# A mixture-of-experts layer: the loop's weight loads split over SyncE's and ScalarE's DMA queues

**Profile.** How to read it: one execution, slowest core, us unless ns; L and a number is a source line. 1 busy time by engine, 2 the same in 40 slices (tenths; PEclk the granted TensorE clock), 3 DMA queues, 4 the chain that set the end, 5 groups by cost and what they waited for, 6 DMA issues and landing times.

```text
span 1056.9 us, 11867 instructions
## 1 busy us (share of the span) xinstructions
PE 966.2 (91%) x4791; PEld 421.7 (40%) x4791; DVE 248.6 (24%) x482; ACT 141.8 (13%) x213; POOL 12.8 (1%) x20
## 2 busy tenths in 40 slices
PE   6979999999999998999899998989999998989995
PEld 4956634343434342433334342423324342424331
DVE  4352521222222121212131211211131312212113
ACT  4340311010101010010101010100001010100102
POOL 0030000000000000000000000000000000000000
PEclk9999899999999999999999999999999999999998
DMA  9983099999999999999999999999999999999993
GB/s 377 408 324 110 26 376 422 425 428 428 427 428 429 427 431 427 428 428 428 428 429 428 427 430 428 430 428 427 430 427 430 428 428 428 428 429 428 427 427 148
DMA packets 32761, 419.96 MB, mean 397 GB/s; under 512 B 4596, under 2 KB 5128, under 8 KB 7112
## 3 DMA queue, kind: packets, MB, share of 16 engines
q1 hardware_dynamic: 32704, 419.71, 94.1%
q10 hardware_dynamic: 40, 0.01, 0.0%
HBM read 418.66 MB, written 1.05 MB: 397 GB/s over the span
## 4 chain that ended last, share of the span: by engine, by line
PE 52%; DMA 43%; DVE 2%; ACT 2%; issue 1%; SPq 0%; ACTq 0%; DVEq 0%
PE ps L824 49%; DMA raw<-in_w_down 39%; DMA raw<-in_w_gu 3%; PE ps L1045 2%; ACT xT L495 1%; DMA cst<-in_consts 1%; ACT pr L444 0%; PE ps L1089 0%; PE ps L931 0%; DVE sm L608 0%; DVE mxs L613 0%; DVE wsp L585 0%; ACT junk L412 0%; DVE outs L815 0%; ACT wsp L421 0%
## 5 line engine op out<-in xcount | busy, mean ns | idle before, releaser
L824 PE MATMUL ps<-raw,xT 128*64 128x512 f32 x2048 | 458.6, 596 | 23.9 <-DMA raw<-in_w_gu 23.9
L824 PEld LDWEIGHTS ps<-raw,xT 128*64 128x64 f32 x2048 | 140.6, 137 | 321.8 <-issue 262.3
L824 PE MATMUL ps<-raw,actT 128*64 128x512 f32 x1024 | 233.4, 597 | 25.1 <-DMA raw<-in_w_down 25.1
L759 DVE TENSOR_TENSOR biased<-ps,biasT 128x1024 f32<-128x1024 f32 x32 | 39.2, 1225 | 555.0 <-PE ps L1045 555.0
L824 PEld LDWEIGHTS ps<-raw,actT 128*64 128x64 f32 x1024 | 72.2, 136 | 161.9 <-issue 147.3
L502 ACT ACTIVATE gu<-ps 128x1024 f32<-128x1024 f32 x32 | 32.7, 1023 | 525.9 <-PE ps L824 525.9
L776 DVE TENSOR_TENSOR acc<-ps,acc 128x512 f32<-128x512 f32 x64 | 41.2, 685 | 133.9 <-PE ps L824 133.9
L824 PE MATMUL ps<-ysc,dispT 64*128 64x512 f32 x272 | 67.8, 615 | 0.8 <-DVE ysc L806 0.8
L824 PEld LDWEIGHTS ps<-disp,h 128*128 128x128 f32 x512 | 63.3, 201 | 12.9 <-issue 12.2
L824 PE MATMUL ps<-disp,h 128*128 128x128 f32 x512 | 66.4, 290 | 0.3 <-DVE disp L720 0.3
L1045 PE MATMUL ps<-cst,gu 128*128 128x128 f32 x256 | 39.4, 297 | 12.7 <-ACT xT L495 11.4
(11 more groups left out here) (141 smaller groups left out, 335.7 us busy)
## 6 DMA issues: line engine op xcount, KB each, us to landing
raw<-in_w_gu SPq DMA_DIRECT2D x128, 2048.0 KB, 32.6
raw<-in_w_down SPq DMA_DIRECT2D x64, 2048.0 KB, 34.8
win<-in_w_in SPq DMA_DIRECT2D x8, 1024.0 KB, 15.2
wout<-in_w_out SPq DMA_DIRECT2D x1, 4096.0 KB, 32.5
acc<-in_x SPq DMA_DIRECT2D x2, 512.0 KB, 3.8
out<-outs SPq DMA_DIRECT2D x2, 512.0 KB, 3.1
gffn<-in_g_ffn SPq DMA_DIRECT2D x1, 512.0 KB, 3.6
gfin<-in_g_final SPq DMA_DIRECT2D x1, 512.0 KB, 3.3
```

The costliest lines, as they stand in the source:

```text
L759: dve.tensor_tensor(biased[:].rearrange("p m x s -> p (m x) s"), turned, bc(biasT[:, :, bass.ds(e, 1)], P, 2 * DC, SLOTS), ALU.add).then_i ...
L824: return pe.matmul(out_, lhsT, rhs, start=start, stop=stop, skip_group_check=shared)
```

**Starting point.**

| | before |
|---|---|
| median of 3 runs (lowest to highest) | 1058.81 us (1057.21 to 1059.02) |
| the profiled execution, its time / its span | 1058.68 us / 1056.9 us |
| TensorE busy | 966.2 us, 91% |
| ScalarE busy | 141.8 us, 13% |
| SyncE's DMA queue (q1) | 419.71 MB, 94.1% of 16 engines' span |
| ScalarE's DMA queue (q10) | 0.01 MB, 0.0% |
| idle of TensorE's matmuls that ended with a `raw` load | 23.9 us (`w_gu`) and 25.1 us (`w_down`) |
| chain that ended last | PE 52%, DMA 43% |

**Computes.**

```python
for e in range(N_EXPERTS):                      # 32
    gu = jnp.dot(t, w_gu[e]) + b_gu[e]          # w_gu[e]: 1024 x 2048
    gate = jnp.minimum(gu[:, :D_EXPERT], SWIGLU_LIMIT)
    lin = jnp.clip(gu[:, D_EXPERT:], -SWIGLU_LIMIT, SWIGLU_LIMIT)
    act = gate * jax.nn.sigmoid(SWIGLU_ALPHA * gate) * (lin + 1.0)
    y = jnp.dot(act, w_down[e]) + b_down[e]     # w_down[e]: 1024 x 1024
    out = out + combine[:, e:e + 1] * y
```

**Change tried.** The unit number k within a pair decides who issues its load: even ones are issued by SyncE at the same waits as before, odd ones by ScalarE at points of its own instruction stream. ScalarE has one new wait, at the head of each iteration; its other issues stand behind waits that were there. ScalarE's loop now covers two pairs for each turn, because the buffer's number must be a constant. The 8 units loaded ahead of the loop stay with SyncE.

```diff
+        def start_load(engine, e, first, s):
+            dst = raw[:, s].rearrange("p r n -> p (r n)")
...
+            engine.dma_start(dst, src).then_inc(raw_loaded[s], 16)
+
+        def start_unit(engine, i, half, k, last):
+            a, nxt = pair_of(i) * 2, pair_of(i + 1) * 2
+            s = buffer(half, k)
+            if k < GU_U + DN_U:
+                start_load(engine, a, k, s)
...
+            else:
+                start_load(engine, nxt + 1, k - ITER_U, s)
...
             def iteration(j, half, last):
                 i = j * 2 + half
...
-                for k in range(EARLY, ITER_U + (0 if last else EARLY)):
...
-                    sp.wait_ge(unit_used, i * ITER_U + PRE_U + at_ - RAW + 1)
...
+                for k in (4, 6) if last else (4, 6, 8, 10, 12, 14):
+                    sp.wait_ge(unit_used, i * ITER_U + PRE_U + k - RAW + 1)
+                    start_unit(sp, i, half, k, last)
...
             sigmoid(0)
...
-            def iteration(i, last):
+            def iteration(j, half, last):
+                i = act.snap(j * 2 + half)
+                act.wait_ge(unit_used, used(i, 0))
+                start_unit(act, i, half, 5, last)
+                start_unit(act, i, half, 7, last)
                 gu_copy(i * 2 + 1, 1, used(i, GU_U))
                 if not last:
+                    start_unit(act, i, half, 9, last)
+                    start_unit(act, i, half, 11, last)
                     gather_copy(0, i * 2 + 3)
                     gather_copy(1, i * 2 + 4)
                 sigmoid(i * 2 + 1)
                 y_copy(i, 0, used(i, 6))
                 if not last:
+                    start_unit(act, i, half, 13, last)
                     gu_copy(i * 2 + 2, 0, used(i, 10))
+                    start_unit(act, i, half, 15, last)
                     sigmoid(i * 2 + 2)
                     y_copy(i, 1, used(i, 12))
...
-            with act.Fori(0, last_pair) as i:
-                iteration(i, False)
-            iteration(last_pair, True)
+            with act.Fori(0, last_two) as j:
+                iteration(j, 0, False)
+                iteration(j, 1, False)
+            iteration(last_two, 0, False)
+            iteration(last_two, 1, True)
```

More of the change, by code:

```diff
@@ L276, in buffer @@
             return (half * ITER_U + PRE_U + k) % RAW
+        def start_load(engine, e, first, s):
+            dst = raw[:, s].rearrange("p r n -> p (r n)")
+            if first < GU_U:
+                src = w_gu[0, bass.ds(e, 1), 2 * first * P:2 * (first + 1) * P, :].rearrange(
+                    "a (p r) n -> p (a r n)", r=2)
+            else:
+                u = first - GU_U
+                src = w_down[0, bass.ds(e, 1), 4 * u * P:4 * (u + 1) * P, :].rearrange(
+                    "a (p r) n -> p (a r n)", r=4)
+            engine.dma_start(dst, src).then_inc(raw_loaded[s], 16)
[4 more added lines that the diff above has]
+                start_load(engine, a, k, s)
+            elif last:
+                start_load(engine, a + 1, k - DN_U, s)
+            elif k < 2 * GU_U + DN_U:
+                start_load(engine, nxt, k - GU_U - DN_U, s)
+            elif k < ITER_U:
+                start_load(engine, a + 1, k - GU_U - DN_U, s)
+            else:
+                start_load(engine, nxt + 1, k - ITER_U, s)
         block = ctx.enter_context(nc.Block())
@@ L293, in load @@
             def load(e, first, s):
[L295 to L303, removed]
+                start_load(sp, e, first, s)
             for c in range(PRE_U):
@@ L328, in iteration @@
                 i = j * 2 + half
-                a = pair_of(i) * 2
-                nxt = pair_of(i + 1) * 2
-                for k in range(EARLY, ITER_U + (0 if last else EARLY)):
-                    if last and k in range(GU_U + DN_U, 2 * GU_U + DN_U):
-                        continue
-                    at_ = k - (GU_U if last and k >= 2 * GU_U + DN_U else 0)
-                    sp.wait_ge(unit_used, i * ITER_U + PRE_U + at_ - RAW + 1)
[L336 to L344, removed]
+                for k in (4, 6) if last else (4, 6, 8, 10, 12, 14):
+                    sp.wait_ge(unit_used, i * ITER_U + PRE_U + k - RAW + 1)
+                    start_unit(sp, i, half, k, last)
             with sp.Fori(0, last_two) as j:
@@ L517, in _ @@
             act.wait_ge(rounds_ready, 1)
-            last_pair = act.snap(act.value_load(further[0:1, 0:1], min_val=0, max_val=T // SLOTS - 1) * PAIRS + (PAIRS - 1))
+            last_two = act.snap(act.value_load(further[0:1, 0:1], min_val=0, max_val=T // SLOTS - 1) * (PAIRS // 2) + (PAIRS // 2 - 1))
             sigmoid(0)
@@ L540, in iteration @@
                     act.activation(ysc[0:SLOTS, 1, :], ps[0:SLOTS, Y[1], :], ACT.Copy).then_inc(outputs_ready, 1)
-            with act.Fori(0, last_pair) as i:
-                iteration(i, False)
-            iteration(last_pair, True)
+            with act.Fori(0, last_two) as j:
[3 more added lines that the diff above has]
+            iteration(last_two, 1, True)
+            last_pair = last_two * 2 + 1
             for t in range(TT):
```

**Effect.** Run time went up by 0.78%.

| | before | after |
|---|---|---|
| median (lowest to highest), 6 runs each | 1058.01 us (1056.39 to 1059.09) | 1066.03 us (1065.06 to 1067.56) |
| ratio, 95% interval | 1 | 1.0078 (1.0065 to 1.0091) |
| the profiled execution, its time / its span | 1058.68 / 1056.9 us | 1065.06 / 1063.3 us |
| TensorE busy | 966.2 us | 971.7 us |
| SyncE's queue q1 / ScalarE's queue q10 | 419.71 / 0.01 MB | 226.76 / 192.95 MB |

The kernel became 0.78% slower, 8 us. The loop's first load is issued at nearly the same time in both, so all of it arises behind that point; from there to the end of the span it is 1056.9 - 133.53 = 923.4 us before and 1063.3 - 133.10 = 930.2 us after, 6.8 us more in these two executions.

The account below looks back on a forecast made before the run. The prediction took the loop to be bound by the volume of its loads. It summed 1058.8 + 5 (start) + 1 (end) to about 1065 us and predicted 1064 us, with a range of 1050 to 1072.

Parts of the forecast that it names:

- The loop is bound by the volume of its loads: Whole loop: TensorE waits for loads; 184 units of 2.097 MB need 899 us at 429 GB/s, ending near 1033.
- The way to the other side: Whole loop: two queues fill gaps, engines keep 436 GB/s, 899 us shrink by 14, near 1050 us; faster: chance 0.25.
- Late odd loads do no harm in the steady stretch: Steady stretch: about seven units in flight, so odd loads issued up to two units later leave engines fed; 429 GB/s still.
- The engines idle for 5 us at the start, and never get it back: Loop's start: units 5 and 7 wait for ScalarE's first sigmoid; engines idle some 2 us, then 3 us: 5 us lost.
- The end costs 1 us: Loop's end: the last two units travel side by side, the second-last lands up to 4.9 us later; taken as 1 us.

**Why the prediction was right, and which term was off.**

The kernel was forecast slower, 1064 us within 1050 to 1072; it took 1066.03 us, 0.78% more than before. The cause is that ScalarE issues its half of the loads late (the first two at 147.78 and 148.40 us, where SyncE had issued them at 136.88 and 143.74), and that this adds to the time at the two ends of the loop only: with both ends given back to SyncE's queue and two queues between, the kernel took 1058.47 us, 0.9991 of before.

- **The loop is bound by the volume of its loads: right.** Both kernels move 428 GB/s from 300 to 1000 us, at a DMA share of 1.01. The way to the other side, that two queues keep the engines fuller (436 GB/s), did not occur. The Trainium skill has a rule on this (DMA: Bandwidth & Descriptors, section "Issuing engines are not separate DMA queues"): DMAs started by different engines run on the same 16 DMA engines, and several issuers save only their own issue time. By that rule nothing was to be won, and the trace agrees with its 428 GB/s in either kernel.
- **Late odd loads do no harm in the steady stretch: right.** In the changed kernel loads land 25.4 to 28.1 us after their issue (medians); at 4.9 us each, five to six units are in flight by this estimate, fewer than the seven of the forecast, and still enough for a DMA share of 1.01. TensorE does wait longer at once (2.45 us where the waits were up to 1.3 us), and behind half of these waits runs the next 16 matmuls in 5.35 us in place of 3.65, but as it waits for loads anyway, this makes the kernel no slower than before: the kernel with both ends in one queue has these too.
- **The engines idle for 5 us at the start, and never get it back: right, a little high.** The engines moved 2.1 MB less in the first 17 us, 4.9 us' worth, and 1.74 MB less in the first 67 us, 4.1 us' worth, so a little was got back. The late start put alone into the one-queue kernel cost 0.33%, 3.5 us; taken out of the changed kernel it gave back 0.45%. Two readings of the forecast were slightly off, without weight in the 5 us: SyncE issued the second load 3.35 us behind the first and not 3.7 (the row's 3.7 us include the second issue), and the last step of the chain on a load ended at 1035.0 us and not near 1033. What the forecast did not see is that ScalarE's third load (unit 9 of the first pair) would have been late as well: with only units 5 and 7 issued early, the engines ran dry 15 us later, and the kernel still took 1065.35 us.
- **The end costs 1 us: the term that was mis-sized.** It is 0.42 to 0.44%, about 4.5 us, close to the 4.9 us that the forecast named as the most. The forecast took 1 us because the last two units were expected to travel side by side and delay the second-last a little. What happened is a matter of order, and not of the last two units alone: SyncE's even units ran ahead, and each of ScalarE's odd ones but the last landed behind the even one that is used after it (the seventh-last at 1019.5 us, the sixth-last at 1017.9). TensorE began the seventh-last unit 8.8 us later than before, counted from the loop's first load, and made up only 2 us of it to the end; the late start accounts for 4.4 of the 8.8. TensorE's last wait was for the third-last unit, with 12.77 us of matmuls left in place of 9.18, but it lasted only 0.31 us. With only the last units put back in one queue, the seventh-last was begun 4.4 us earlier and the kernel took 1062.62 us. That the end costs this much is shown by the runs; how the order brings it about is read from one execution of each kernel.

The sum with the measured terms is 1058.0 + 3.5 to 4.8 + 4.5, 1066.0 to 1067.3 us; 1066.03 was measured. With the start in one queue and the end on two, the kernel took 1062.36 us, but the one execution of it that was profiled took 1057.92. In that one the odd units at the end landed ahead of the even ones (the seventh-last at 1011.0 us, the sixth-last at 1014.6), which agrees with this account; why they did so there is open.

**What to carry to other kernels.**

In this loop, which is bound by the bytes of its loads, a second queue on the same DMA engines added nothing, and what counted is when the engines had nothing queued and in which order the loads landed. Look at the two ends: at the start, when few loads are in flight, each load has to be issued at the moment its buffer is free, so an engine with work of its own is a poor issuer there; at the end, units should land in the order in which they are used, so that the engine that uses them is not held up with much of its work still ahead. If one late issue is repaired, look for the next late one in line before counting the gain.

**What the runs showed of the hardware.**

- Two queues share the 16 DMA engines without loss or gain: 428 GB/s with one queue and with two, and the median from issue to landing fell from 32.6 us (`w_gu`, one queue) to 28.1 (SyncE) and 25.5 (ScalarE), at the same rate: fewer loads were in flight at once (an estimate from these numbers, at 4.9 us for a unit: 6.7 before, 5.2 to 5.7 after).
- Behind six of the twelve waits of 2.42 to 2.46 us in the kernel after (from 353 us on), TensorE's granted clock fell to 0.50 of 2.4 GHz, which is the 1.2 GHz level; here is the stretch behind the matmuls' start at 706.35 us:

```profile
708.00:710.00 2.00, 2.00 (x6) 0.49 (x4) 0.00 (x0) 0.00 (x0) 0.00 (x0) 0.50 0.98 418
...
712.00:714.00 2.00, 2.00 (x12) 0.68 (x10) 0.00 (x0) 0.77 (x1) 0.00 (x0) 1.00 1.00 426
```

  Behind the other six it stayed at 1.00, as here:

```profile
588.89 3.65 PE L839 MATMUL ps<-raw,xT 128*64 128x512 f32 x16 [2.46 <-DMA raw<-in_w_gu]
```

  What tells the two kinds of wait apart is open. The waits of up to 1.3 us in the kernel before left the clock at 1.00 (16 matmuls in 3.65 us behind them). That TensorE falls to half its clock behind waits for DMA is also what the Trainium skill tells of (TensorE: Matmul & The Clock Gate, section "HAM oscillation — how this bites in real kernels"). The trace agrees in part: it fell behind six of twelve such waits, with 1.7 us lost at each of the six.
- Issuing a load took ScalarE's DMA-issuing part 0.34 to 0.46 us and did not hold up the copy beside it: `gu_copy` at 164.46 us took its usual 1.02 us with two issues beside it.
